# A hybrid mLSTM and attention layer: two filler tiles per mLSTM head instead of three, and two more Strassen pairs

**Profiler page.** The page is one execution under the profiler, slowest core; times in us unless marked ns, Lnnn a source line. Parts: engine busy times, 40 slices in busy tenths (PEclk is TensorE's granted clock), DMA queues, the critical chain, the costliest instruction groups (busy, mean ns, idle before and its releaser), DMA issues.

```text
span 1965.4 us, 32202 instructions
## 1 busy us (share of the span) xinstructions
PE 1930.6 (98%) x12538; PEld 1794.6 (91%) x12538; DVE 1206.1 (61%) x2089; ACT 667.8 (34%) x1015; POOL 109.9 (6%) x195
## 2 busy tenths in 40 slices
PE   6999999999999999999999999999999999999998
PEld 2589999999999999999999999899889999988886
DVE  3268766666666666665766664465556777783224
ACT  3443333333333333332555554232224222242221
POOL 2010000000000000000000000000002000000000
PEclk9999999999999999999999999999999999999999
DMA  9952353333333333334632323364354666634224
GB/s 370 398 180 76 113 166 112 112 112 112 112 112 112 112 112 112 112 112 133 178 105 82 114 83 106 101 149 133 102 127 145 199 206 184 207 116 138 83 77 160
DMA packets 297392, 274.11 MB, mean 139 GB/s; under 512 B 20016, under 2 KB 244024, under 8 KB 295392
## 3 DMA queue, kind: packets, MB, share of 16 engines
q1 hardware_dynamic: 283120, 216.71, 37.2%
q0 software_dynamic: 13888, 56.05, 7.9%
q10 hardware_dynamic: 304, 0.25, 0.0%
HBM read 235.14 MB, written 40.44 MB: 140 GB/s over the span
## 4 chain that ended last, share of the span: by engine, by line
PE 91%; DMA 3%; DVE 3%; SPq 1%; issue 1%; ACT 1%; POOL 0%; DVEq 0%; POOLq 0%; ACTq 0%
PE bank L2026 20%; PE bank L2106 12%; PE bank L2099 12%; PE bank L2100 12%; PE bank L2318 10%; PE bank L2035 10%; DMA WORK<-in_w_ada_dram 2%; PE bank L1945 2%; PE bank L2222 2%; PE bank L2164 2%; PE bank L2001 2%; PE bank L2211 1%; PE bank L2224 1%; PE bank L2144 1%; PE bank L1981 1%
## 5 line engine op out<-in xcount | busy, mean ns | idle before, releaser
L2026 PE MATMUL bank<-XH,WH 128*128 128x320 f32 x1472 | 346.5, 317 | 2.8 <-DVE XL L1819 2.1
L1023 ACT ACTIVATE WH<-RAW 128x1024 fp32r<-128x1024 f32 x195 | 206.6, 1060 | 386.3 <-PE bank L2106 306.3
L2026 PE MATMUL bank<-XL,WH 128*128 128x320 f32 x1472 | 335.2, 309 | 0.0
L1455 DVE TENSOR_TENSOR WL<-RAW,WH 128x1024 fp32r<-128x1024 f32 x195 | 238.4, 1223 | 142.3 <-ACT WH L1023 142.3
L902 ACT ACTIVATE WH<-RAW 128x1024 fp32r<-128x1024 f32 x122 | 129.1, 1059 | 533.3 <-PE bank L2035 408.7
L2026 PEld LDWEIGHTS bank<-XH,WH 128*128 128x128 f32 x1472 | 244.1, 188 | 10.4 <-issue 7.6
L2026 PEld LDWEIGHTS bank<-XL,WH 128*128 128x128 f32 x1472 | 246.1, 188 | 0.0
L2035 PE MATMUL bank<-XH,WL 128*128 128x320 f32 x1472 | 238.5, 311 | 0.0
L2035 PEld LDWEIGHTS bank<-XH,WL 128*128 128x128 f32 x1472 | 220.1, 188 | 3.6 <-issue 3.4
L2100 PE MATMUL bank<-XL,WH 128*128 128x320 f32 x720 | 212.5, 309 | 0.0
L2099 PE MATMUL bank<-XH,WH 128*128 128x320 f32 x720 | 212.5, 309 | 0.0
(11 more groups left out here) (242 smaller groups left out, 2987.6 us busy)
## 6 DMA issues: line engine op xcount, KB each, us to landing
RAW<-in_w_in_dram SPq DMA_DIRECT2D x165, 512.0 KB, 3.8
WORK<-in_w_ada_dram SPq DMA_DIRECT2D x71, 512.0 KB, 8.7
proj_dram<-OUTS POOLq DMA_DIRECT2D x92, 320.0 KB, 2.5
RAW<-in_w_out_dram SPq DMA_DIRECT2D x32, 512.0 KB, 3.8
RAW<-in_w_ada_dram SPq DMA_DIRECT2D x25, 512.0 KB, 9.4
WORK<-proj_dram SPq DMA_DIRECT2D x16, 640.0 KB, 4.8
WORK<-proj_dram POOLq DMA_DIRECT2D x32, 320.0 KB, 3.3
RAW<-in_w_proj_a_dram SPq DMA_DIRECT2D x16, 512.0 KB, 4.5
```

What stands on the lines that cost most here:

```text
L1023: ins = nc.scalar.activation(WH[:, (j + p) % 2, :], pair_raw(j, p), ACT.Copy)
L1455: V.tensor_tensor(WL[:, w, :], pair_raw(j, p), WH[:, w, :].bitcast(F32), ALU.subtract)\
L2026: pe.matmul(banks[n][:, 0:HALF_TOK], wh[:, k, :], x[:, k0 + k, n * HALF_TOK:(n + 1) * HALF_TOK], start=(first and k == 0 and wi == 0), sto ...
```

**Old kernel.**

| what | value |
|---|---|
| time, median of 3 runs | 1967.35 us (1966.06 to 1967.43) |
| span of the profiled execution | 1965.4 us |
| PE busy | 1930.6 us (98%), 12538 matmuls |
| DVE busy | 1206.1 us (61%) |
| ACT busy | 667.8 us (34%) |
| chain that ended last | PE 91%, DMA 3%, DVE 3% |
| 1233.15 to 1514.30 us, the heads: PE, DVE, ACT busy | 279.10, 162.67, 84.67 us of 281.15 |
| one head, 1303.44 to 1373.72 us: PE, DVE, ACT busy | 70.28, 39.75, 20.13 us of 70.28 |

**Reference program.**

```python
u = rmsnorm(x, norm_pre_w) * (1 + scale) + shift          # 640 tokens: 512 latent, 128 context
aq, ak, av, az, mq, mk, mv, mo, mz, mg, ga, gb = split_proj(u, w_in)
...
y_a, C, n, m = mlstm_branch(mq, mk, mv, mo, mz, mg, b_gates, mlstm_norm_w, C0, n0, m0)
merged = jax.nn.sigmoid(ga) * (y_a @ w_proj_a) + jax.nn.sigmoid(gb) * (y_b @ w_proj_b)
out = rmsnorm(merged @ w_out, norm_post_w)

# mlstm_branch, per head, in both directions:
num = einsum(sc, vc) + w_inter[..., None] * einsum(qc, C)
den = sum(sc, axis=2) + w_inter * einsum(qc, n)
h = num / maximum(abs(den), exp(-mt))[..., None]
h = head_norm(h_f + flip(h_b), norm_w)
y = h * sigmoid(mo) * silu(mz)
```

**Patch.** Two tiles instead of three stand beside each head, and a step of a head now goes with a third of a half tile (16 filler matmuls) where it went with a half (24). The four gate tiles that this leaves over are made in two more Strassen pairs, 32 pairs in all. The low part of a weight half is split in the second third of the half tile before it. The loads of the merge's first weights are issued inside the same loop.

```diff
-T_PAIR, T_L1, T_L2, T_MERGE, T_OUT, T_END = 4, 64, 78, 90, 106, 122
+T_PAIR, T_L1, T_L2, T_MERGE, T_OUT, T_END = 4, 68, 82, 90, 106, 122
 PAIRS = (T_L1 - T_PAIR) // 2
 PAIRS_PLAIN = 27
 GATES_PAIRED = 2 * (PAIRS - PAIRS_PLAIN)
-L1_TILES, L2_TILES = 14, 3
+L1_TILES, L2_TILES = 14, 2
...
-            for s in range(2 * L2_TILES * M_HEADS):
-                if s > 6 and s % 6 == 4:
-                    row_loads(s // 6)
-                in_tile(T_L2 + s // 2, 0, COL_MERGE + P * (GATES_PAIRED + L1_TILES + s // 2), (s % 2,))
+            for s in range(2 * L2_TILES * M_HEADS + 4):
+                if s > 4 and s % 4 == 0:
+                    row_loads(s // 4 - 1)
+                if s < 2 * L2_TILES * M_HEADS:
+                    in_tile(T_L2 + s // 2, 0, COL_MERGE + P * (GATES_PAIRED + L1_TILES + s // 2), (s % 2,))
+                else:
+                    merge_half(0, (s - 16) // 2, s % 2)
                 for h in range(M_HEADS):
-                    if s == (3 if h == 0 else 6 * h + 3):
+                    if s == 4 * h + 3:
...
-                    if s == 6 * h + 4:
+                    if s == 4 * h + 4:
...
-                    if s == 6 * h + 5:
+                    if s == 4 * h + 5:
...
-            for k in range(2):
-                for x in range(2):
-                    merge_half(0, k, x)
...
                     pool.dma_start(MVT, head_rows(RB_MZ, h)).then_inc(ml_gates_in, 16)
-                if k == 2:
                     pool.wait_ge(ml_var, h + 1)
...
-            for q in range(4 * L2_TILES * M_HEADS):
-                s, part = divmod(q, 2)
+            for q in range(6 * L2_TILES * M_HEADS):
+                s, part = divmod(q, 3)
...
-                if part and s + 1 < 2 * L2_TILES * M_HEADS:
+                if part == 1 and s + 1 < 2 * L2_TILES * M_HEADS:
                     lo(0, 0, 2 * T_L2 + s + 1)
...
                     pe.wait_ge(hi_done, 2 * t + x + 1)
-                    high_products(banks, w, 8 * x, range(0, 4), x == 0)
-                else:
-                    high_products(banks, w, 8 * x, range(6, 8), x == 0)
+                    high_products(banks, w, 8 * x, range(0, 3), x == 0)
+                elif part == 1:
+                    high_products(banks, w, 8 * x, range(4, 7), x == 0)
+                else:
                     pe.wait_ge(lo_done, 2 * t + x + 1)
-                    low_products(banks, w, 8 * x, x == 1, range(0, 4))
+                    low_products(banks, w, 8 * x, x == 1, range(0, 6))
                 for h, r in phases(q):
                     inside(h, r)
                 if part == 0:
-                    high_products(banks, w, 8 * x, range(4, 6), x == 0)
-                else:
-                    low_products(banks, w, 8 * x, x == 1, range(4, 8)).then_inc(w_used, 1)
+                    high_products(banks, w, 8 * x, range(3, 4), x == 0)
+                elif part == 1:
+                    high_products(banks, w, 8 * x, range(7, 8), x == 0)
+                else:
+                    low_products(banks, w, 8 * x, x == 1, range(6, 8)).then_inc(w_used, 1)
```

More of the change, by code:

```diff
@@ L674, in row_loads, with merge_half @@
                     sp.dma_start(RB[:, r, :], rrow[h + 4 * r, :].partition_broadcast(P)).then_inc(ml_in, 16)
-            for s in range(2 * L2_TILES * M_HEADS):
-                if s > 6 and s % 6 == 4:
-                    row_loads(s // 6)
-                in_tile(T_L2 + s // 2, 0, COL_MERGE + P * (GATES_PAIRED + L1_TILES + s // 2), (s % 2,))
+            def merge_half(i, k, x):
+                g = 2 * (T_MERGE + k) + x
+                w_half(4 * i + (g - 3), g, g % 4, (w_pa_v, w_pb_v)[x][:, :, bass.ds(P * k + 2 * P * i, P)])
+            for s in range(2 * L2_TILES * M_HEADS + 4):
[5 more added lines that the diff above has]
+                    merge_half(0, (s - 16) // 2, s % 2)
                 for h in range(M_HEADS):
-                    if s == (3 if h == 0 else 6 * h + 3):
+                    if s == 4 * h + 3:
                         if h == 0:
@@ L702, in gada_load @@
                              w_ada_v[:, bass.ds(2 * i, 2), 4096 + 512 * m:4608 + 512 * m]).then_inc(gada_in[m % 2], 16)
-            def merge_half(i, k, x):
-                g = 2 * (T_MERGE + k) + x
-                w_half(4 * i + (g - 3), g, g % 4, (w_pa_v, w_pb_v)[x][:, :, bass.ds(P * k + 2 * P * i, P)])
             def out_piece(n, q):
```

**Predicted.** TensorE was taken to bound the kernel around a head. Waits of 24 us, 19 of them at three head boundaries, less 7 us of saved products made it 17 us slower: 1984 us, range 1975 to 1991.

**Effect.** Change in run time: +1.1%.

The changed kernel takes 1989.16 us (median of 4 runs, 1988.32 to 1990.81), the kernel before 1967.39 us beside it: a ratio of 1.0113, with a 95% interval of 1.0100 to 1.0126. It is 21.8 us slower. The prediction was 1984 us, with 1975 to 1991 as its range.

The account below looks back on a forecast made before the run.

Parts of the forecast that it names:

- two hidden chains of each head: In each head: context products to normalisation, 9.9 us against 7.9 us of TensorE work; normalisation to copied values, 16.9 against 12.5.
- The gain: Four tiles of 96 products become two Strassen pairs of 168: 48 products vanish, saving 7.0 us, 1.76 us per head.
- The waits in a head: TensorE waits about 2.0 us for the normalisation and about 4.4 us for the next head's keys and before its scores.
- Entering the first head: At the start of the first head: a wait of about 1 us.
- The last head and the merge: At the end of the heads: a 2 us wait for the normalisation and some 1.7 us before the merge.
- The sum: Over all heads and the merge: waits of 24 us less 7 us saved, 17 us slower, 1984 us.
- the 24 us of waits: TensorE's waits: 19 us at three head boundaries, 2 and 1.7 us at last head and merge, about 1 us entering.
- The other side: At head boundaries: loads land sooner, VectorE closes chains faster, waits under 1.7 us, 1966 us; chances: faster 0.04, within 0.2% 0.05.

**Why the prediction was right, and what it missed.**

**Direction and main cause: right.** It said that the two more pairs win 7 us and that a third less cover turns two hidden chains of each head into waits of TensorE. Measured: 21.8 us slower (1967.4 to 1989.2 us). The main cause is the lost cover. With 8 extra filler products put back in each of the 48 steps of the changed kernel, 56.3 us of work, the time rose only from 1989.2 to 2013.7 us, every wait inside the heads was gone and a head took 70.2 us as before: the cover took away 56.3 - 24.5 = 31.8 us of waits and slow products, some 2 of them at the merge, where the kernel before had them too.

**The gain: right.** 48 products at 0.1466 us were to save 7.0 us: four tiles take 56.3 us, two pairs 49.2. In the chain, the last transposed probabilities of the attention (PE L2164 x4 before, L2163 x4 after) start at 1223.07 us before and at 1272.11 us after: the two pairs cost 49.0 us, and the gain is 7.3.

**The waits in a head: right in place and nearly in size.** Behind the context products of a head, where VectorE's normalisation has to be done before the transposes, it expected 2.0 us; the traces show up to 0.5 us at the state product and 1.3 us at the transposes. At the boundary, where the next head's loads have to land, it expected 4.4 us; measured were 0.8 to 0.9 us for the keys and 2.7 to 3.5 us before the scores. Entering the first head was given 1 us and took 1.2. The last head and the merge were given 2 + 1.7 us and show 1.8 us, and 2.8 in place of 2.1 before the merge. In all it had 24 us; TensorE's idle time in this stretch grew by 22.8 - 2.1 = 20.7 us.

**The missing term: the clock.** The sum priced a wait at its own length and all products at 0.1466 us. But behind these gaps of 2.7 to 3.5 us the granted clock fell to 0.50, the lower of its two levels, 1.2 GHz, and the 16 score products took 8.5, 8.8 and 8.8 us at heads 2 to 4 where they had taken 6.87. With dummy products in that gap the clock stayed at 1.00 and the scores took 7.1 us, so that the clock costs 1.6 us at each of the three, 4.8 us. The Trainium skill, "TensorE: Matmul & The Clock Gate", in Part 1, describes a gate that sets the clock by how busy the array has lately been, at one of two levels. These traces agree with it, with 0.50 behind the gap and 1.00 with the gap filled.

The losses add up to 23.0 + 7.3 = 30.3 us in the spans: the span grew by 23.0 although four tiles became two pairs. Of these, 20.7 are idle time. The scores of the four heads took 33.3 us in place of 4 x 6.87 = 27.5: 5.8 us, of which 4.8 are the clock and 1.0 the start behind a wait. The first 32 products of the merge took 7.05 us, at a granted clock of 0.77, where they had taken 6.02: 1.0 us. That leaves 2.8 us. They fit the products right behind the other waits: at four heads the state product took 1.14 us for 0.87 and the finished head's transposes 1.54 for 1.19, and at three the next head's transposes took 1.50 for 1.31, 3.0 us together.

So the 24 us of waits were nearly right as a sum, 20.7 us idle and 2.8 us of slow starts, because the chains that end the waits took what it had said: at the second head's boundary 9.9 us from the context products to the end of the normalisation (1319.50 to 1329.38 us) and 16.9 us from there to the copied values (1329.38 to 1346.26 us). What it left out altogether are the 5.8 us at the scores and 1.0 us at the merge, and the kernel came out 5 us above its 1984.

**What the boundary waits for.** The prediction laid it to loads that only the z gates set free. For the keys and queries that holds. But it isn't the release alone: what moving the rows' loads and leaving them out points to is the time for which all four loads together hold the DMA engines. With the rows' loads issued before the keys the wait moved from the scores to the keys, 3.1 to 3.3 us, and the kernel still took 1986.3 us. With these loads left out for heads 2 to 4, 0.64 MB of 1.9, it took 1979.1 us and the wait before the scores was gone. Whether the bytes of the row loads or their kind makes them long stays open. Behind it lies a third chain that the prediction had not seen, the state loads, which wait for the stores of the head before: once the scores came sooner, the read-outs waited 4.7 us for them; with the stores left out as well that wait was gone, at 1976.1 us. So what was taken from one wait was partly given back at the next.

**The other side.** The strongest way to no loss was loads that land much sooner, with waits under 1.7 us a head, 1966 us. The loads took 9.3 us from the z gates to the last landing, as before (1333.0 to 1342.3 us, against 1362.7 to 1372.0 us). The reason given for a sooner landing, an earlier weight load, could not help: in the kernel before, the DMA engines had gone quiet by 1362.5 us, before the first of these loads was issued, so that the weight load never ran beside them. And VectorE closed its chains when the sum had assumed, no sooner.

**What to carry to other kernels.**

Filler work on the busiest engine isn't idle padding: before taking some away, follow each hidden chain from its release to its use and compare it with the filler that is left between the two; here 7 us of products saved uncovered 21 us of waits. A wait on TensorE may cost more than its length, since the clock behind it can fall: 1.6 us more at each of three boundaries here. And where several loads are released close together and hold the DMA engines one after the other, look at when the last of them lands: here another order moved a wait of some 3 us from one use to another and didn't take it away.

**What the runs showed of the hardware.**

The length of a gap doesn't settle alone whether the clock falls. With the row loads ahead of the keys, TensorE stood still at three boundaries for 3.11, 3.34 and 3.12 us. The chain of that kernel behind the three gaps:

```profile
1336.61 3.11 issue
1339.72 1.50 PE bank L1944 x12
1341.22 2.35 PE bank L2025 x16
...
1398.57 3.34 issue
1401.91 1.72 PE bank L1944 x12
1403.63 3.68 PE bank L2025 x16
...
1462.23 3.12 issue
1465.34 2.79 PE bank L1944 x12
```

Behind the first the 12 transposes take 1.50 us and 16 filler products 2.35, full speed; behind the second the 16 products take 3.68 us, at a granted clock of 0.61; behind the third, of the same length as the first, the transposes already take 2.79. In the changed kernel gaps of 2.66 us before the third head's scores and of 2.80 us before the merge were enough (0.51 from 1530 to 1532 us, behind the second), while gaps of 0.5 to 1.3 us, several per head, left the products behind them near full speed. Dummy products that nothing needs kept the clock at 1.00.

A product right behind a wait also costs more at full clock: the 16 scores took 7.13 us behind a gap of 1.2 us, and 6.87 us with filler products running straight into them, all at 1.00. And a high DMA share is no measure of the bytes moved: within one head boundary the engines moved 407 GB/s at a share of 1.04 and, 2 us later, 173 GB/s at 0.96.
